# Channel sums of a convolution norm: from four TensorE products to GpSimd adds and one product

## The diff under test

GpSimd adds the four channel blocks to one, in two adds (blocks 0, 1 to blocks 2, 3, then the two halves), into the buffer of the convolution input, which is no longer read. TensorE multiplies this sum once with the ones. That is done for the mean and for the variance. The variance product moves from behind gate unit 9 to behind the first half of gate unit 10.

```diff
+        c_flat = c_u.rearrange("p c t -> p (c t)")
+        c_sum = c_u[:, 1, 0:S2]
+        c_pair = c_flat[:, 2 * (PAD + S2):2 * (PAD + S2) + 2 * S2].rearrange("p (c t) -> p c t", c=2)
...
+            for n, (x, ready) in enumerate(((c_acc, (s_taps, TAPS * CB)), (c_sig, (s_csq, 1)))):
+                pool.wait_ge(*ready)
+                if n:
+                    pool.wait_ge(s_mean_ps, 1)
+                nc.gpsimd.tensor_tensor(c_pair, x[:, 0:2, :], x[:, 2:4, :], ALU.add).then_inc(s_cpair, 1)
+                pool.wait_ge(s_cpair, n + 1)
+                nc.gpsimd.tensor_tensor(c_sum, c_pair[:, 0, :], c_pair[:, 1, :], ALU.add).then_inc(s_csum, 1)
...
-            def over_channels(x, done):
-
-                for c in range(CB):
-                    last = mm(bank(6)[:, 0:S2], ones[:], x[:, c, :], start=c == 0, stop=c == CB - 1)
-                last.then_inc(done, 1)
+            def over_channels(n, done):
+
+                pe.wait_ge(s_csum, n + 1)
+                mm(bank(6)[:, 0:S2], ones[:], c_sum, start=True, stop=True).then_inc(done, 1)
 
             cols_by_tokens(9, 9, (0,))
-            pe.wait_ge(s_taps, TAPS * CB)
-            over_channels(c_acc, s_mean_ps)
+            over_channels(0, s_mean_ps)
             cols_by_tokens(9, 9, (1,))
-            pe.wait_ge(s_csq, 1)
-            over_channels(c_sig, s_var_ps)
...
-            cols_by_tokens(10, 10)
+            cols_by_tokens(10, 10, (0,))
+            over_channels(1, s_var_ps)
+            cols_by_tokens(10, 10, (1,))
             pe.wait_ge(s_hon, 1)
             pe.wait_ge(s_cvar, 1)
             turn4(h_o, 6, s_hoT_ps)
```

More of the change, by code:

```diff
@@ L210, in hybrid_decoder_layer @@
         s_mean_ps = sem("conv_mean_in_psum")
+        s_cpair = sem("conv_channel_pairs_added")
+        s_csum = sem("conv_channel_sums_ready")
         s_cdev = sem("conv_deviation_ready")
```

## What the kernel has to compute

```python
def conformer_conv(a, b, w_dw, b_dw, ln_g, ln_b):
    u = a * jax.nn.sigmoid(b)
    u = depthwise_causal_conv(u, w_dw)          # 31 taps, 512 channels
    uf = u.astype(jnp.float32) + b_dw
    mu = jnp.mean(uf, axis=-1, keepdims=True)   # over the 512 channels
    var = jnp.mean(jnp.square(uf - mu), axis=-1, keepdims=True)
    uf = (uf - mu) * lax.rsqrt(var + LN_EPS) * ln_g + ln_b
    return jax.nn.silu(uf)

y_conv = conformer_conv(ca, cb, ...) @ w_conv_o
gates = jax.nn.sigmoid(gl + b_gate)             # 3 x 1024 columns
merged = gates[0] * y_att + gates[1] * y_rec + gates[2] * y_conv
```

## Baseline

| | before |
|---|---|
| median of 3 runs | 782.42 us |
| profiled execution, its own time | 784.35 us |
| its span | 782.6 us |
| TensorE busy (matmul) | 731.4 us, 93% |
| VectorE busy | 236.9 us, 30% |
| ScalarE busy | 125.1 us, 16% |
| GpSimd busy | 15.2 us, 2% |
| mean DMA rate, 190 to 250 us | 129 GB/s |
| mean DMA rate, 500 to 700 us | 427 GB/s |

### One profiled run, no edit

One profiled execution on the slowest core, in us unless ns is written; L12 is line 12 of the kernel. 1 busy time (PEld: TensorE's weight loads), 2 busy tenths in 40 slices (PEclk: granted clock), 3 DMA queues, 4 the chain that ended last, 5 costly groups with the idle time before them and its releaser, 6 DMA issues.

```text
span 782.6 us, 10241 instructions
## 1 busy us (share of the span) xinstructions
PE 731.4 (93%) x4215; PEld 441.5 (56%) x4215; DVE 236.9 (30%) x568; ACT 125.1 (16%) x247; POOL 15.2 (2%) x35
## 2 busy tenths in 40 slices
PE   7999999999999999999999999999999689869985
PEld 6859954488888884554345344444444334343442
DVE  3537399651405013562112112211121111111111
ACT  2433001124214110211001101001011001000011
POOL 1022000000000000000000000000000000000000
PEclk9999999999999999999999999999999899989999
DMA  9962245354232692589999999999999999999994
GB/s 311 386 241 90 106 136 187 109 183 147 108 108 108 255 389 108 220 342 414 414 394 404 432 427 428 425 428 426 427 426 427 426 428 427 427 427 428 428 427 163
DMA packets 37807, 246.29 MB, mean 315 GB/s; under 512 B 4435, under 2 KB 6656, under 8 KB 25474
## 3 DMA queue, kind: packets, MB, share of 16 engines
q1 hardware_dynamic: 35362, 245.47, 77.3%
q10 hardware_dynamic: 2400, 0.17, 0.2%
HBM read 244.58 MB, written 1.05 MB: 314 GB/s over the span
## 4 chain that ended last, share of the span: by engine, by line
PE 74%; DMA 22%; ACT 1%; DVE 1%; issue 1%; POOL 0%; SPq 0%; POOLq 0%; DVEq 0%
PE ps L1318 18%; PE ps L1564 13%; DMA ring<-in_w_exp_in_dram 10%; PE ps L1330 9%; PE ps L1581 7%; DMA ring<-in_w_exp_out_dram 6%; DMA arena<-in_w_exp_in_dram 6%; PE ps L1342 5%; PE ps L1542 4%; PE ps L1619 4%; PE ps L1490 4%; PE ps L1361 2%; PE ps L1596 2%; PE ps L1614 1%; PE ps L1278 1%; PE ps L1507 1%
## 5 line engine op out<-in xcount | busy, mean ns | idle before, releaser
L1318 PE MATMUL ps<-xs_hT,ring 128*128 128x256 f32 x640 | 140.9, 380 | 1.3 <-DVE xs_hT L782 1.3
L1318 PEld LDWEIGHTS ps<-xs_hT,ring 128*128 128x128 f32 x640 | 120.8, 190 | 18.6 <-DVE xs_hT L782 1.6
L1564 PE MATMUL ps<-ring,arena 128*64 128x512 f32 x352 | 82.1, 613 | 3.7 <-DMA ring<-in_w_exp_in_dram 3.7
L1330 PE MATMUL ps<-ring,xs_hT 128*128 128x512 f32 x160 | 69.2, 592 | 0.0
L1564 PEld LDWEIGHTS ps<-ring,arena 128*64 128x64 f32 x352 | 28.3, 135 | 53.9 <-issue 50.8
L1206 DVE TENSOR_TENSOR arena<-arena,ps 128x256 f32<-128x256 f32 x20 | 12.2, 608 | 140.8 <-ACT arena L708 140.8
L1542 PEld LDWEIGHTS ps<-causal,arena 128*128 128x128 f32 x416 | 47.4, 192 | 8.4 <-issue 8.4
L1330 PEld LDWEIGHTS ps<-ring,xs_hT 128*128 128x128 f32 x160 | 30.2, 190 | 36.9 <-issue 36.8
L1564 PE MATMUL ps<-arena 128*64 128x512 f32 x208 | 49.0, 613 | 1.6 <-DMA arena<-in_w_exp_in_dram 1.6
L1542 PE MATMUL ps<-causal,arena 128*128 128x128 f32 x416 | 49.8, 278 | 0.0
L1619 PE MATMUL ps<-level_mask,chunk_keep 128*128 128x512 f32 x104 | 48.1, 605 | 1.0 <-DVE level_mask L1232 1.0
(11 more groups left out here) (239 smaller groups left out, 611.6 us busy)
## 6 DMA issues: line engine op xcount, KB each, us to landing
ring<-in_w_exp_in_dram SPq DMA_DIRECT2D x35, 2048.0 KB, 35.2
arena<-in_w_exp_in_dram SPq DMA_DIRECT2D x23, 2048.0 KB, 34.4
ring<-in_w_exp_out_dram SPq DMA_DIRECT2D x17, 2048.0 KB, 36.4
ring<-in_w_in_dram SPq DMA_DIRECT2D x14, 2048.0 KB, 10.1
arena<-in_w_exp_out_dram SPq DMA_DIRECT2D x12, 2048.0 KB, 35.1
xs_hT<-in_w_exp_in_dram SPq DMA_DIRECT2D x6, 2048.0 KB, 34.1
ring<-in_w_out_dram SPq DMA_DIRECT2D x2, 2048.0 KB, 8.2
xs_hT<-in_w_exp_out_dram SPq DMA_DIRECT2D x2, 2048.0 KB, 37.2
```

What stands on the lines that cost most here:

```text
L1318: last = mm(o[:, c * S2:(c + 1) * S2], w[:, k, c * P:(c + 1) * P], hT[:, k, :], start=k == 0, stop=k == KD - 1)
L1330: last = mm(o[:, a * W:(a + 1) * W], hT[:, k, a * P:(a + 1) * P], w[:, k, :], start=k == 0, stop=k == KD - 1)
L1564: last = mm(ps[f * CAP:(f + 1) * CAP, 6 + n % 2, :].rearrange("p (g q b) -> p g q b", g=2, b=2), xg[:, k, at_slot:at_slot + CAP], high_col ...
```

## Measured

The kernel needs nearly the same time, 0.27% less.

Over 14 runs of each, the kernel after took 781.19 us (median; 779.63 to 784.14) and the kernel before 784.21 us (781.52 to 785.68). The ratio is 0.9973 with a 95% interval of 0.9961 to 0.9985. That is a gain of 0.27%, or 2.1 us (1.2 to 3.1) on 784.21 us. The interval does not hold 1, so the gain is real, but it lies on both sides of 0.3%; the two medians by themselves differ by 3.0 us. One of all the runs in this document, a run of the kernel before at 797.6 us and a granted clock of 0.945, was in a slower state of the chip and is left out of every ratio and mean.

A forecast was written before the change was run, and what follows sets the result against it. TensorE was taken to set the pace where the change acts; removing 2 x 3 x 0.43 = 2.6 us of its work, kept through the expert loads, gave 782.4 - 2.6 = 779.8 us, range 778.5 to 782.0.

The forecast's parts named there:

- TensorE's path: Convolution norm: both channel products stand on the chain that ended last, back to back with the gate unit, no wait between.
- last sum: Whole kernel: 782.4 - 2.6 = 779.8 us, the starting time less the TensorE work removed.
- the terms on TensorE: Mean and variance products: each keeps one of four multiplications, removing 2 x 3 x 0.43 = 2.6 us and adding none.
- The move of the variance product: Gate unit 10: TensorE comes to the variance product at 176.5 us, 6 us after GpSimd's second pair, so no wait.
- The feared delay of the convolution output: Before the branch product: conv output about 6 us later than forecast, TensorE waits 5 us, about 785 us; slower had 0.06.
- A margin of 1.0 us before the branch product: Conv output ready at about 184.6 us; TensorE wants it at 185.6, after the second half unit and the transposes.
- A pair of adds: GpSimd, idle then: about 2 us per pair, an estimate; first pair free, second ended by 170 us.
- The step that the expert loads keep the gain: Later chain: loads at 427 GB/s start when TensorE frees buffers, so 2.6 us earlier too, keeping the gain.
- the likeliest case: Whole kernel: faster, with the gain just above the bound, chance 0.63; within 0.3% had 0.31.

## Looking back

### Why the prediction was right about TensorE's path and wrong in its last sum

**The main cause of the gain is the TensorE work taken away.** Six float32 products of 128x256 at 0.43 us each, 2.6 us together, left a stretch in which TensorE never waits. With each of the two products made four times over and all else as in the changed kernel, the time was 784.4 us, ratio 1.0010 to the kernel before, where the change itself has 0.9973. The difference is 0.37%, or 2.9 us (about 1.6 us either way).

**The path and the terms on TensorE held.** It was forecast that the transposes behind gate unit 10 would start 2.6 us earlier; they start at 183.85 us and not 186.45. It was forecast that the first branch product would start at 185.6; it starts at 185.60.

**The move of the variance product was rightly counted as free.** Moving it alone, with the four products kept, gave a ratio of 1.0004 (0.9987 to 1.0021). What the move does is keep the gain: with the adds, but the product at its old place, TensorE waited 1.29 us for GpSimd, and the ratio was 1.0000 (0.9988 to 1.0012).

**The feared delay of the convolution output did not come.** A margin of 1.0 us before the branch product was forecast; it was 1.5 us, as the 7.6 us from the variance to the last swish had held 0.48 us in which VectorE was still busy, and it was free this time. A pair of adds was taken to need about 2 us. The first pair took 2.1 us, but the second took 2.9 us, as GpSimd and VectorE held each other up, which the prediction had left out. It was ready at 170.84 and not by 170, 5.5 us before TensorE came for it, so this cost nothing.

**The step that the expert loads keep the gain held.** Their stream starts when TensorE frees buffers: in the kernel before the DMA queue waited 111.3 us in all for one line of TensorE's expert products. When 24 products (10.4 us) were added at the same place, the first expert load on the chain started 11.7 us later and the time rose by 11.7 us (9.2 to 14.2); 1.2 us of the 11.7 in the profile came from a lower clock in the router. So nothing that can be seen is absorbed by the stretch that runs at 427 GB/s.

**The step that failed is the last sum, 782.4 - 2.6 = 779.8 us.** It left out a cost of the adds and began from too low a time; neither fault lies on TensorE.

First, a term is missing: GpSimd's adds are not free in the time of the program, though they are free in the span. Mean time minus span rose from 1.77 us (29 runs) to 2.25 us (14 runs). With the adds put beside the untouched kernel before, their sums read by nobody, it was 2.14 us against 1.78 us, at an unchanged mean span of 781.8 us; with the two new semaphores declared and not used it stayed at 1.78 us. So 0.4 to 0.5 of the 2.6 us are given back where no row of the trace lies. What is left is 2.1 to 2.2 us, and the measured ratio of 0.9973 on 784.21 us is 2.1 us. The times alone could not show this, as their interval of 1.2 to 3.1 us holds 2.6 us too; the comparison of time minus span does. The term moves the forecast across the bound of 0.3% above which the likeliest case was put: 2.6 us is 0.33%, 2.1 us is 0.27%.

Second, the start was too low, and by more than the missing term. The 782.42 us of the kernel before was the median of 3 runs; over 14 runs it was 784.21 us, 1.8 us more. Runs of one kernel spread over 4 us, more than the whole effect. From 784.21 us the forecast gain leads to 781.6 us, and 2.1 us lead to 782.1 us. The median after, 781.19 us, lies in the forecast range of 778.5 to 782.0, but 784.21 x 0.9973 = 782.1 lies just above it. The range had too little room upward for the spread of the starting value.

**What stays open.** What the chip does in the 0.4 us outside the span isn't shown; only that it comes with GpSimd's four added instructions and the waits that belong to them, and not with the two semaphores alone. Whether the instructions or the waits bring it wasn't tried. Nor is it shown why it is 0.46 to 0.48 us where each sum is one product, and 0.34 to 0.36 us where TensorE makes four. The profiled span fell by 4.1 us, of which 1.1 us are the clock in the router, seen in one execution; the mean spans (781.9 and 779.4, from different sets of runs) differ by 2.5 us, so it isn't claimed that the change keeps the clock up. The mean granted clock over the runs was 0.9901 after and 0.9892 in 29 runs before, and within each of these two kernels the runs at a higher clock were the shorter ones, so some tenths of a microsecond of the measured gain may be the clock's.

### What to carry to other kernels

Where TensorE never waits, its work can count one for one, even hundreds of microseconds ahead of a stretch that is bound by loads, if TensorE's progress starts those loads, as it did here. When work goes to an idle engine, ask for three prices: the wait at the old place (1.29 us here, so the consumer has to move back too), the engine that it gets in the way of (VectorE here), and the part outside the span; the last is seen only when time minus span is compared run by run. A time that is to hold a gain of 0.3% should not start from a median of 3 runs when single runs spread by 0.5%.

### What the runs showed of the hardware that was not expected

**Four adds on GpSimd, with their waits, cost time outside the span.** Mean time minus span was 2.25 us in the kernel after, 2.23 us with the variance product at its old place, 2.11 us with each product made four times over, and 2.14 us with the adds beside the untouched kernel before. In the kernels without the adds it was 1.77 to 1.81 us.

**GpSimd and VectorE hold each other up.** Alone, GpSimd's add of 128x256 took 0.72 us, as in the first pair of the kernel after:

```profile
148.08 1.27 POOL L554 TENSOR_TENSOR arena<-arena 128x512 f32<-128x512 f32 x1 [67.86 <-DVE arena L921]
149.43 0.72 POOL L556 TENSOR_TENSOR arena<-arena 128x256 f32<-128x256 f32 x1
```

In the second pair it took 1.59 us, and VectorE's product of two arena operands took 2.23 us. In the kernel before, with no add beside it, that took 1.22 us:

```profile
169.32 1.22 DVE L937 TENSOR_TENSOR arena<-arena 128x1024 f32<-128x1024 f32 x1
```

They took turns: VectorE's started at 168.03, while GpSimd's first add ran until 169.17, and ended at 170.26, 1.1 us after that; GpSimd's second add ended at 170.84, 0.6 us after VectorE's. The Trainium skill says in SBUF — State Buffer, section "Who interferes with whom", that a VectorE instruction with two SBUF inputs contends with a GpSimd instruction that reads SBUF, and that the shared pair is an exclusive lock. The trace agrees: VectorE lost 1.01 us and GpSimd 0.87 us, and the three other profiles with the adds have the same 2.23 to 2.24 and 1.59 us. It cost nothing in the kernel after, as TensorE was 5.5 us away; with the variance product at its old place it was most of the 1.29 us that TensorE waited.

**The granted clock falls in the router in most executions.** Seven of the eight profiled executions show the eight products there at 4.9 to 6.3 us (5.06 before, 6.29 with sixteen products per sum), with a granted clock of 0.50 to 0.70 over 4 us. Only the profiled execution of the kernel after shows 3.7 us for them, with a granted clock of 1.00. Just ahead of them TensorE waits 0.78 us for VectorE, but it does so in the kernel after too, so this wait alone does not tell the two apart; what does isn't shown. One profile of each kernel can thus differ by about 1 us for this alone.
